# Down projections of four SwiGLU layers: one operand difference made inside the loop, another held in PSUM, and the low parts of the first output pair moved to VectorE

### What does this kernel compute?

```python
# first block, two layers of this form around a mixer
h = h + 0.5 * rmsnorm(swiglu(rmsnorm(h, gn[0]), ffn_w_in[i, 0], ffn_w_out[i, 0]), gn[1])
# second block, two layers of this form around a mixer
h = h + 0.5 * swiglu_2(rms_norm(h, ffn1_norm[l]), ffn1_w_gate[l], ffn1_w_up[l], ffn1_w_down[l])

def swiglu_2(x, w_gate, w_up, w_down):
    return (jax.nn.silu(x @ w_gate) * (x @ w_up)) @ w_down
```

### What was edited?

1. T1 = B12 - B11 was two operations of 1024 columns after the loop. It is now made in place, over B12, tile by tile in the first eight passes of the loop that follow the first, one operation of 256 columns (264 in the first layer) each. The hidden tiles are renumbered for it, so that the left blocks come first, and the weights are loaded in an order that fits.
2. In the layers of 512 tokens T2 is written to PSUM (four banks, two for each half). T3 is now T2 - B11, and T3, T4 and the low and high parts of T2 read it there. Half 0 of T2 and of T4 is made before the last hidden tile is done.
3. Every low part of the first pair, but that of A11, is made by VectorE; GpSimd made B11, B21, half of B22, A12, S3 and A22 before.
4. The units alternate between two PSUM banks in place of three. In all layers ScalarE copies a unit's result out of PSUM. In the third and fourth layer VectorE then adds them to the residual from SBUF, two tiles at a time (`merge`, four times).
5. Unit 1 now waits for the last hidden tile; it was unit 2 before.

```diff
+        def left_difference(st):
+            v.wait_ge(c_s["hid"], count(c_at["hid"] + NCONV + 1, st))
+            t1 = hid_half(st, 1, n)
+            v.tensor_tensor(t1, t1, hid_half(st, 0, n), ALU.subtract).then_inc(down_s["x_sum"], 1)
...
-                dve_x_sum(v, i, "T1", 0)
...
-                dve_x_sum(v, i, "T1", 1)
+            if left:
+                left_difference(prev)
...
-        hid_lo(3, 6)
+        hid_lo(3, 4)
+        dve_x_sum(v, i, "T2", 0)
+        hid_lo(4, 6)
+        dve_x_sum(v, i, "T4", 0)
         hidden(end)
...
+        if name == "T2" and n == SEQ:
+            return ps[:, 6 - 2 * p:8 - 2 * p, :].rearrange("p b (k t) -> p (b k) t", k=2)
...
-            ins = v.tensor_tensor(to, b22, b12, ALU.subtract)
+            ins = v.tensor_tensor(to, x_plain_part("T2", p, n), b11, ALU.subtract)
...
         def keep(j):
-            if i < 2:
-                act.wait_ge(unit_done, STARTED + u0 + j + 1)
-                act.activation(tile(ybuf, j, n), bank(down_bank(j, n), n), ACT.Copy).then_inc(s["kept"], 1)
+            act.wait_ge(unit_done, STARTED + u0 + j + 1)
+            act.activation(tile(ybuf, j, n), bank(down_bank(j, n), n), ACT.Copy).then_inc(s["kept"], 1)
...
     def down_bank(j, n):
-        return ((0, 4, 2) if n == TOK else (3, 4, 5))[j % 3]
+        return ((0, 2) if n == TOK else (3, 2))[j % 2]
...
-        def out(j):
+        def merge(d):
             if i >= 2:
-                v.wait_ge(unit_done, STARTED + u0 + j + 1)
-                y = tile(hT, j, n)
-                v.scalar_tensor_tensor(out=y, in0=bank(down_bank(j, n), n), scalar=0.5, in1=y, op0=ALU.mult, op1=ALU.add) \
-                 .then_inc(s["kept"], 1)
+                v.wait_ge(s["kept"], down_at[i]["kept"] + 2 * d + 2)
+                h = tiles_of(hT, 2 * d, n)
+                v.scalar_tensor_tensor(out=h, in0=tiles_of(ybuf, 2 * d, n), scalar=0.5, in1=h, op0=ALU.mult, op1=ALU.add) \
+                 .then_inc(s["post"], 1)
...
             if j == 1:
-                pe.wait_ge(*done(i, "gate", (None, NFAST - 1)))
-            if j == 2:
                 pe.wait_ge(hid_s, hid_at + KF)
-            if j >= 3:
-                pe.wait_ge(s["kept"], down_at[i]["kept"] + j - 2)
+            if j >= 2:
+                pe.wait_ge(s["kept"], down_at[i]["kept"] + j - 1)
```

More of the change, by code:

```diff
@@ L389, in link, with ff_of @@
         e.wait_ge(steps[name], step_count[name])
+    def ff_of(c):
+        return c + DOWN_CONV if c < DOWN_HALF else c - DOWN_HALF + NCONV if c < RIGHT else c + NCONV
     def load_ffn(sp, i):
@@ L415, in load_ffn @@
                     slot_read(sp, u)
-                load(u, g, q)
+                load(u, g, q if q < NCONV else ff_of(q - NCONV))
         for c in range(2, NFAST):
@@ L420, in load_ffn @@
             sp.wait_ge(*done(i, "lo_A12", (None, c - 2)))
-            load(u, 0, NCONV + c)
+            load(u, 0, ff_of(c))
             sp.wait_ge(*done(i, "lo_A22", (None, c - 2)))
-            load(u + 1, 1, NCONV + c)
+            load(u + 1, 1, ff_of(c))
         u0 += NU_UP
@@ L627, in unit @@
                 .then_inc(lo_done, 1)
[L629 to L634, removed]
         def lo(d, block):
@@ L644, in lo @@
                 ins.then_inc(s["lo_pool"], 1)
-        for j in range(5):
+        for j in range(KD):
             unit(j)
[L648 to L654, removed]
         lo(0, "A11")
[L656 to L659, removed]
         for d in (1, 2):
@@ L1558, in x_halves @@
         return xop_f[:, first:first + 2 * step].rearrange("p (a n) -> p a n", a=2)[:, :, 0:h]
-    CONV_HID = [KF - NCONV + 2 + q for q in range(NCONV)] + list(range(DOWN_CONV - NCONV))
-    LEFT, RIGHT = DOWN_CONV - NCONV, DOWN_CONV - NCONV + DOWN_HALF
+    CONV_HID = [KF - NCONV + 2 + q for q in range(NCONV)] + [DOWN_HALF + q for q in range(DOWN_CONV - NCONV)]
+    LEFT, RIGHT = 0, DOWN_HALF + DOWN_CONV - NCONV
     IN_HID = dict(B11=(LEFT, 0), B12=(LEFT, 1), B21=(RIGHT, 0), B22=(RIGHT, 1))
     X_SUMS = ["T1", "T2", "T3", "T4"]
+    X_SUM_MADE = [("T2", 0), ("T4", 0), ("T2", 1), ("T3", 0), ("T3", 1), ("T4", 1)]
     X_HI_MADE = ["T1", "B11", "T2", "B21", "T3", "B22", "T4"]
-    X_LO_DVE = [("T1", 0), ("T1", 1), ("T2", 0), ("T2", 1), ("T3", 0), ("T3", 1), ("B22", 1), ("T4", 0), ("T4", 1)]
-    X_LO_AFTER = dict(T1=["T2"], T2=["T4"], T3=[], T4=[], B11=["T1"], B21=["T4"], B22=["T2", "T3"])
+    X_LO_AFTER = dict(T1=[], T2=["T3", "T4"], T3=[], T4=[], B11=["T3"], B21=["T4"], B22=["T2"])
     X_HI_AT = dict(T1=(("xop", 8), ("xop", 10)), T2=(("xop", 16), ("xop", 18)), B11=(("xop", 20), ("xop", 22)),
-                   T3=(("hid", 20), ("hid", 22)), B22=(("xop", 0), ("xop", 2)), T4=(("xop", 4), ("hid", 0)))
+                   T3=(("hid", 20), ("hid", 22)), B22=(("xop", 0), ("xop", 2)), T4=(("xop", 4), ("hid", DOWN_HALF)))
     X_LO_AT = dict(T1=(("hid", 18), ("xop", 6)), T2=(("xop", 12), ("xop", 14)), T3=(("xop", 24), ("xop", 26)))
@@ L1579, in program @@
         + [["A11", "A12", "S2", "A22", "S3", "S1", "S4"]]
-    D_LO_DVE = [["S1", "S2", "S4"]] * 3 + [["S2", "S1", "S4"]]
-    LO_POOL = [("B11", 0), ("B11", 1), ("B21", 0), ("B21", 1), ("A11", 0), ("A12", 0), ("S3", 0), ("B22", 0), ("A22", 0)]
-    LO_POOL += [(block, d) for d in (1, 2) for block in ("A11", "A12", "S3", "A22")]
+    LO_DVE = [(x, p) for x in ("T1", "B11", "T2", "B21") for p in range(2)] + [("S1", 0), ("S2", 0)]
+    LO_DVE += [("A12", 0), ("T3", 0), ("T3", 1), ("S3", 0), ("B22", 0), ("B22", 1), ("S4", 0), ("A22", 0), ("T4", 0), ("T4", 1)]
+    LO_DVE += [("S1", 1), ("S2", 1), ("S4", 1), ("S1", 2), ("S2", 2), ("S4", 2), ("S2", 3), ("S1", 3), ("S4", 3)]
+    LO_POOL = [("A11", 0)] + [(block, d) for d in (1, 2) for block in ("A11", "A12", "S3", "A22")]
     LO_POOL += [(block, 3) for block in ("A11", "A12", "A22", "S3")]
@@ L1633, in x_plain_part @@
             return hid_part(hid_f, name, p, n)
+        if name == "T1":
+            return hid_part(hid_f, "B12", p, n)
+        if name == "T2" and n == SEQ:
+            return ps[:, 6 - 2 * p:8 - 2 * p, :].rearrange("p b (k t) -> p (b k) t", k=2)
         if name == "T4":
@@ L1639, in x_sum_made @@
     def x_sum_made(i, name, p):
-        return down_s["x_sum"], down_at[i]["x_sum"] + 2 * X_SUMS.index(name) + p + 1
+        if name == "T1":
+            return down_s["x_sum"], down_at[i]["x_sum"] + 4 * p + 4
+        return down_s["x_sum"], down_at[i]["x_sum"] + DOWN_HALF + X_SUM_MADE.index((name, p)) + 1
     def x_hi_made(i, name, p):
@@ L1645, in x_lo_made @@
     def x_lo_made(i, name, p):
-        if (name, p) in LO_POOL:
-            return down_s["lo_pool"], down_at[i]["lo_pool"] + LO_POOL.index((name, p)) + 1
-        return down_s["x_lo_dve"], down_at[i]["x_lo_dve"] + X_LO_DVE.index((name, p)) + 1
+        return down_s["lo_dve"], down_at[i]["lo_dve"] + LO_DVE.index((name, p)) + 1
     def x_place_free(e, i, name, p):
         end = (None, NFAST - 1)
+        if name == "T2":
+            e.wait_ge(*x_sum_made(i, "T3", p))
+            e.wait_ge(*x_sum_made(i, "T4", p))
         if name in ("T1", "T2", "B11"):
@@ L1655, in x_place_free @@
         elif name == "B21":
-            e.wait_ge(*x_sum_made(i, "T3", p))
+            e.wait_ge(*x_lo_made(i, "T1", p))
+            e.wait_ge(*x_sum_made(i, "T2", p))
         else:
@@ L1708, in down_post @@
     def down_post(i, d, name):
-        return down_s["post"], down_at[i]["post"] + 6 * d + D_POSTS[d].index(name) + 1
+        merged = 0 if i < 2 else d + 1
+        if name == "merge":
+            return down_s["post"], down_at[i]["post"] + 6 * d + merged
+        return down_s["post"], down_at[i]["post"] + 6 * d + merged + D_POSTS[d].index(name) + 1
     def down_bank(j, n):
-        return ((0, 4, 2) if n == TOK else (3, 4, 5))[j % 3]
+        return ((0, 2) if n == TOK else (3, 2))[j % 2]
     def down_banks(d):
@@ L2057, in dve_ffn @@
         body(start)
-        with v.Fori(0, NFAST // 2 - 1) as r:
-            body((r, 1))
-            body((r, 2))
+        with v.Fori(0, DOWN_HALF // 2) as r:
+            body((r, 1), True)
+            body((r, 2), True)
+        with v.Fori(0, NFAST // 2 - 1 - DOWN_HALF // 2) as r:
+            body((r, DOWN_HALF + 1))
+            body((r, DOWN_HALF + 2))
         end = (None, NFAST - 1)
@@ L2070, in dve_x_sum @@
         n, s, end = FFNS[i]["n"], down_s, (None, NFAST - 1)
-        b11, b12, b21, b22 = [hid_part(hid_f, b, p, n) for b in ("B11", "B12", "B21", "B22")]
+        b11, b21, b22 = [hid_part(hid_f, b, p, n) for b in ("B11", "B21", "B22")]
         to = x_plain_part(name, p, n)
[L2073 to L2077, removed]
         if name == "T2":
@@ L2080, in dve_x_sum @@
             v.wait_ge(*x_sum_made(i, "T1", p))
-            v.wait_ge(*done(i, "M2", end))
+            if n == TOK:
+                v.wait_ge(*done(i, "M2", end))
+            elif p == 0:
+                v.wait_ge(*done(i, "S3", end))
+                v.wait_ge(*done(i, "lo_S1", end))
```

(80 more changed lines are left out.)

18 lines of the change are left out of this document (9 added, 9 removed).

### What does the profiler show before the change?

The page is one execution under the profiler, slowest core; times in us unless marked ns, Lnnn a source line. Parts: engine busy times, 40 slices in busy tenths (PEclk is TensorE's granted clock), DMA queues, the critical chain, the costliest instruction groups (busy, mean ns, idle before and its releaser), DMA issues. The chain is left out here.

```text
span 2018.5 us, 38192 instructions
## 1 busy us (share of the span) xinstructions
PE 1934.3 (96%) x13945; PEld 1776.0 (88%) x13945; DVE 1487.6 (74%) x1892; ACT 1018.0 (50%) x1679; POOL 987.0 (49%) x553
## 2 busy tenths in 40 slices
PE   8999989999999999989999998899999999999898
PEld 8999989997779899979989997897775778999688
DVE  5876796785456977896787779777666548777966
ACT  5566644525225566644556664445245445666343
POOL 3455575634336455575635558454441043555743
PEclk9999999999999999999999999999999999999999
DMA  6233323322322233323323333243311032333232
GB/s 172 63 104 104 90 78 106 94 56 78 100 63 73 74 105 110 89 82 102 97 73 108 111 101 97 74 116 99 78 53 42 6 91 72 110 109 97 81 84 84
DMA packets 344603, 178.04 MB, mean 88 GB/s; under 512 B 18715, under 2 KB 340118, under 8 KB 344494
## 3 DMA queue, kind: packets, MB, share of 16 engines
q1 hardware_dynamic: 342640, 175.46, 30.6%
q10 hardware_dynamic: 1854, 1.07, 0.2%
HBM read 174.42 MB, written 2.10 MB: 87 GB/s over the span
## 5 line engine op out<-in xcount | busy, mean ns | idle before, releaser
L3374 PE MATMUL ps<-xop,whi 128*128 128x256 f32 (+1 forms) x4032 | 726.2, 283 | 16.9 <-issue 8.9
L3374 PEld LDWEIGHTS ps<-xop,whi 128*128 128x128 f32 x4032 | 623.7, 189 | 19.7 <-issue 10.9
L3374 PE MATMUL ps<-xop,wlo 128*128 128x256 f32 (+1 forms) x2016 | 569.4, 282 | 0.0
L533 POOL TENSOR_TENSOR wlo<-raw,whi 128x1024 fp32r<-128x1024 f32 x94 | 234.7, 2506 | 379.0 <-ACT whi L710 373.9
L592 POOL TENSOR_TENSOR wlo<-raw,whi 128x512 fp32r<-128x512 f32 x212 | 290.8, 1377 | 219.9 <-ACT whi L840 219.9
L3374 PEld LDWEIGHTS ps<-xop,wlo 128*128 128x128 f32 x2016 | 380.9, 189 | 0.0
L840 ACT ACTIVATE whi<-stage 128x512 fp32r<-128x512 f32 x216 | 136.6, 632 | 208.4 <-DVE stage L1934 130.0
L3312 PE MATMUL ps<-xop,whi 128*128 128x256 f32 (+1 forms) x896 | 220.9, 290 | 11.6 <-ACT ybuf L943 6.1
L3049 PE MATMUL ps<-xhi,whi 128*128 128x512 f32 (+2 forms) x624 | 211.0, 367 | 1.1 <-DVE xlo L1830 0.9
L3312 PE MATMUL ps<-hid_r,whi 128*128 128x256 f32 (+1 forms) x768 | 196.6, 290 | 15.0 <-DVE hT L2110 8.6
L3049 PE MATMUL ps<-xlo,whi 128*128 128x512 f32 (+2 forms) x624 | 204.6, 357 | 0.0
(11 more groups left out here) (458 smaller groups left out, 4133.8 us busy)
## 6 DMA issues: line engine op xcount, KB each, us to landing
raw<-in_ffn_w_in SPq DMA_DIRECT2D x88, 512.0 KB, 3.8
raw<-in_ffn_w_gate SPq DMA_DIRECT2D x44, 512.0 KB, 3.8
raw<-in_ffn_w_up SPq DMA_DIRECT2D x44, 512.0 KB, 3.8
raw<-in_ffn_w_out SPq DMA_DIRECT2D x32, 512.0 KB, 4.2
raw<-in_ffn_w_down SPq DMA_DIRECT2D x32, 512.0 KB, 4.4
raw<-in_a_w_in SPq DMA_DIRECT2D x24, 512.0 KB, 4.0
raw<-in_w_in SPq DMA_DIRECT2D x19, 512.0 KB, 3.9
raw<-in_ffn_w_out SPq DMA_DIRECT2D x16, 384.0 KB, 3.4
```

The source lines that it names most:

```text
L533: pool.tensor_tensor(wlo[:, u % SLOTS, :], raw[:, u % SLOTS, :], whi[:, u % SLOTS, :].bitcast(F32), ALU.subtract).then_inc(lo_done, 1)
L3374: ins = pe.matmul(ps[:, bank_, 0:h], w[l][:, k * P:(k + 1) * P], x[r][:, k * h:(k + 1) * h], start=start and k == 0 and q == 0, stop=k == ...
```

### How fast was the old version?

| | |
|---|---|
| time, median of 3 runs | 2018.33 us (2016.88 to 2023.79) |
| profiled execution: its own time, its span | 2020.32 us, 2018.5 us |
| TensorE (PE) busy | 1934.3 us, 96% of the span |
| VectorE (DVE) busy | 1487.6 us, 74% |
| ScalarE (ACT) busy | 1018.0 us, 50% |
| GpSimd (POOL) busy | 987.0 us, 49% |
| PE share of the chain that ended last | 26%; DVE 4%, issue 2%, ACT 2% |

### Faster or slower?

New time over old: 0.9852, so faster.

| | before | after |
|---|---|---|
| time, median | 2021.06 us (4 runs) | 1990.72 us (4 runs, 1989.73 to 1993.96) |
| ratio, 95% interval | | 0.9852 [0.9831, 0.9874] |
| profiled execution: its own time, its span | 2020.32, 2018.5 us | 1993.96, 1992.2 us |
| PE / DVE / ACT / POOL busy, us | 1934.3 / 1487.6 / 1018.0 / 987.0 | 1924.7 / 1455.2 / 1025.9 / 876.9 |
| mean granted clock of TensorE | 0.983 | 0.989 |

The change takes 30 us off (26.3 us between the two profiled spans). TensorE multiplies as much as before (13945 matmuls in both profiles), and of the 26.3 us, 9.6 are busy time of TensorE, which ran at a higher mean clock, and 16.7 are idle time; VectorE is busy for 32.4 us less, although it took over eight low parts a layer, and GpSimd for 110.1 us less.

A forecast was written before the change was run, and what follows sets the result against it. TensorE bounds the kernel but waits for VectorE where the change acts: 30 us of waits and 10 of clock go, 11 come, about 29 us less, taken as 27 for later merge waits; 1991 us, range 1976 to 2011.

The forecast's parts named there:

- The bank wait: Fourth layer: one TensorE wait of 5.28 us, a bank given back only after T3 and T4; goes as ScalarE frees banks.
- 30 of the 35.4 us of waits: Units and pairs, four layers: TensorE's waits for VectorE's additions, 14.9 + 10.7 + 9.8 us; 30 us of them go.
- 11 us would come: New costs: 10 us of longer waits in the first two units, 1 us for T1's operations in the loop.
- Later pairs may wait for the merges: Later pairs: TensorE may wait anew for VectorE's merges, so the gain is taken as 27 us, not 29.
- The first units wait 10 us more: First two units: T2 and T4 stand ahead of the last hidden tile; about 2.5 us a layer, 10 us.
- T2 in PSUM makes T3 cost 1.3 us: T3's two operations, 2.8 us each beside GpSimd, take about 1.3 us each with T2 in PSUM.
- T1 in the loop costs 0.7 us each at most, 1 us in all: Loop: T1's eight operations fit in VectorE's idle time, 34 us in 160; at most 0.7 us each, 1 us in all.
- About 10 us of clock come back: TensorE's granted clock: some 24 us at most lost over four stretches of the last passes and after; 10 us go.
- VectorE's extra work: Eight low parts and residual merges, about 10 us a layer, given back by shorter operations, T1 and eight dropped additions.
- The strongest counter-argument: Pairs 0 and 1: VectorE, with eight low parts in series, becomes the limit; some 10 us a layer, ending at 2030 us.

### Why was the prediction right, and which of its steps were not?

Forecast were 1991 us, 1976 to 2011, faster, as 27 us less than the 2018.33 us of three runs; measured were 1990.72 us beside 2021.06 us (four runs), ratio 0.9852 [0.9831, 0.9874]. The total came out, and the mechanism, TensorE waiting for VectorE where the change acts, was right. That the sum came out so well is in part luck: more waits went than forecast and more came, and the two errors made up for each other.

The main cause: before the change TensorE waited in the first output pair for a VectorE whose series of operations came late and in a bad order; the change removes most of those waits. In layers 1 and 2 the first pair had three waits of 2.71, 2.10 and 2.34 us, and of 3.40, 2.20 and 4.01 us; the changed kernel has one each, of 0.93 and 1.13 us. Over the four layers the waits in the first pair went from 26.0 to 4.4 us. Two things take them away:

- The order. With VectorE's order in that pair changed alone, and no operation added or removed, the kernel took 2003.8 us beside 2023.0 us, ratio 0.9910 [0.9881, 0.9940]: 19 us. The changed kernel has such an order too.
- VectorE comes earlier. It starts the first sum of the weights (S1) 29.2 to 31.8 us after the loop's end, where it was 35.3 to 36.5 us before, with the new order alone and with the new bank handling alone. No single part makes this: with T1 back after the loop, T2 back in SBUF or the low parts back on GpSimd it still was 29.7 to 32.5 us.

Step by step:

- **The bank wait was priced at its length, 14.9 us. Failed.** It did go, to nothing, but it was worth nothing by itself: with the bank handling changed alone, the kernel took 2022.93 us, ratio 1.0014 [0.9997, 1.0031]. TensorE reached the first pairs of layers 3 and 4 earlier and waited there 10.1 us more, because ScalarE's copy stood behind the high part of S1, and that waited 10.73 us for VectorE's sum in layer 4; another 7.5 us came in their later pairs, behind VectorE's merges. The units of layers 3 and 4 took 39.7 and 40.2 us after the change where they had taken 44.5 and 46.0; that VectorE's earlier arrival is what makes this count in the total is argued from these waits, and no run took the new bank handling out of the changed kernel.
- **The order inside the first pair was not priced at all. Failed by omission.** The forecast spoke of shorter operations and a PSUM operand. Of the two parts that were run alone, the order and the bank handling, the order has the effect: it puts additions of 0.4 us ahead of low parts that wait for ScalarE.
- **30 of the 35.4 us of waits would go. Too few, and on too small a base.** The base left out 6.1 us named as ScalarE's copy, which was the same VectorE lateness one step on. Of the 41.5 us with it, all but the 0.6 us in later pairs of layers 3 and 4 stood in the units and first pairs, and those went.
- **Against this, 11 us would come and 2 for the merges. Too little.** In their place stand 26.2 us: 10.5 for the additions in the later pairs of layers 3 and 4, 0.2 in those of layers 1 and 2, 4.4 for T4's low parts and 11.1 more in the first units. The waits listed fell by 15.3 us in all, from 43.7 (the 41.5 and 2.2 in the first units) to 28.4; the forecast's terms make 17.
- **Later pairs may wait for the merges: 2 us. Too small.** With three of the four merges left out the wait fell from 10.5 to 3.0 us and the pairs of layers 3 and 4 took 9.9 us less; the median was 1985.93 us, 4.8 us less, with an interval that overlaps. In layer 4 the pairs took 93.0 us after the change against 90.8 before.
- **The first units wait 10 us more. Right.** The waits of units 0 and 1 for the low parts and the last hidden tile went from 2.2 to 13.3 us, 11.1 more.
- **T2 in PSUM makes T3 cost 1.3 us. Right in the operation, of no weight in the time.** T3 took 1.2 us each in layer 4. But with T2 back in SBUF everywhere the kernel took 1992.05 us, 1.3 us more: T3's two took 4.02 us again, and in the changed kernel VectorE has 5.8 us of idle time ahead of the weights' first sum in that layer.
- **T1 in the loop costs 0.7 us each at most, 1 us in all. Right.** They take 0.41 us each, and TensorE is busy for 159.92 of 160 us there. The waits of TensorE named issue at the loop's end, which the forecast did not have, fell from 8.9 to 5.5 us; with T1 made after the loop again they were 9.1 us. The row is from the groups of VectorE by line in 160 us of the fourth layer's loop (busy us, mean ns, idle before):

```profile
L1996 DVE TENSOR_TENSOR hid_f<-hid_f x8 | 3.3, 409 | 0.0
```

- **About 10 us of clock come back. Right.** TensorE was busy for 9.6 us less with the same number of matmuls. By the mean granted clock it is 12.4 us: 1 - 0.983 of 2018.5 us is 34.3 us, 1 - 0.989 of 1992.2 us is 21.9 us.
- **VectorE's extra work, about 10 us a layer, would be given back. It was given back and more.** VectorE was busy for 32.4 us less. One reason is that the low parts cost it little: with them back on GpSimd, thirty-two operations fewer, it was busy for 1443.7 us in place of 1455.2, 11.5 us less.
- **The strongest counter-argument, that VectorE becomes the limit of pairs 0 and 1, did not come true for pair 0**: its low parts ran at 1.2 us each but for one of T4 (3.33 us in layer 1), because GpSimd was mostly silent. In the later pairs of layers 3 and 4 TensorE does wait for VectorE anew, 10.5 us.

What stays open: with the low parts given back to GpSimd alone the changed kernel took 1999.57 us, 9 us more, and the waits in its pairs are only 1.2 us longer. T1's move and T3's place inside the changed kernel each show 0.2% with intervals that overlap the changed kernel's. How the 11 us beyond the new order split between the low parts, the banks and the rest is not settled, since no two parts were undone together.

### What carries over to other kernels?

A wait is worth its length only if what comes next is ready: before a bank wait is priced, look at what the waiting engine will need right after it and when the busiest helper engine gets there. In a fixed series, put the short operation that frees another engine ahead of long ones that nobody needs yet, above all ahead of those that wait themselves; with nothing else changed this was worth 0.9% here, although 8.7 us of new waits came behind it. A wait whose named releaser is a quick copy should be followed back through that engine's own series.

### What did the runs show of the hardware?

Here a VectorE operation on two SBUF inputs took up to 2.8 times as long beside a busy GpSimd. The groups of VectorE by line in the first layer's units, 255 to 296 us of the kernel before and then 253 to 294 us of the changed one (work and count, busy us, mean ns, idle before):

```profile
L2139 DVE TENSOR_TENSOR xop<-xop_f,xop 128x1056 fp32r<-128x1056 f32 x3 | 10.3, 3490 | 0.0
```
```profile
L2151 DVE TENSOR_TENSOR xop<-xop_f,xop 128x1056 fp32r<-128x1056 f32 x2 | 4.1, 2072 | 0.0
...
L2151 DVE TENSOR_TENSOR xop<-hid_f,xop 128x1056 fp32r<-128x1056 f32 x1 | 1.2, 1247 | 0.0
```

The same size takes 3490, 2072 or 1247 ns, as GpSimd is at work nearly all the time, part of it or not at all. With one input in PSUM it is not slowed. T3's two operations in the fourth layer of the changed kernel, T2 in PSUM, with GpSimd beside them, and then both with T2 back in SBUF:

```profile
1860.79 2.35 DVE L2094 TENSOR_TENSOR xop_f<-ps,hid_f 128x1024 f32<-128x1024 f32 x2
```
```profile
1860.96 1.84 POOL L629 TENSOR_TENSOR wlo<-raw,whi 128x768 fp32r<-128x768 f32 x1 [3.69 <-ACT whi L919]
```
```profile
1862.28 4.02 DVE L2090 TENSOR_TENSOR xop_f<-xop_f,hid_f 128x1024 f32<-128x1024 f32 x2
```
```profile
1861.77 2.31 POOL L629 TENSOR_TENSOR wlo<-raw,whi 128x768 fp32r<-128x768 f32 x1 [3.02 <-ACT whi L919]
```

So thirty-two low parts more cost VectorE only 11.5 us of busy time, where 1.2 us each would be 39 us (an estimate): with them on GpSimd its other operations run longer. The Trainium skill, SBUF — State Buffer, section "SBUF: two separate sides", states that VectorE with two SBUF inputs and GpSimd share a port pair that one of them holds for a whole instruction. The traces agree: with the low parts back on GpSimd, a low part of VectorE that began 0.13 us after one of GpSimd took 3.40 us and ended 1.08 us after GpSimd's end, though it takes 1.22 us by itself, and the pair with T2 in PSUM was not held up. No run here isolates the lock.

Waits of 2 to 3 us cost TensorE more than their length here; one of 0.93 us did not. The first pair of the first layer, in windows of the kernel before, of the one with the new order alone, and of the changed one (columns as above, the granted clock after POOL's):

```profile
292.00:320.00 28.00, 23.14 (x148) 22.72 (x149) 21.01 (x17) 12.72 (x15) 13.67 (x5) 0.82 0.26 75
```
```profile
290.00:318.00 28.00, 24.87 (x178) 24.47 (x178) 25.87 (x19) 14.30 (x15) 13.49 (x5) 0.89 0.26 76
```
```profile
290.00:318.00 28.00, 27.07 (x223) 26.88 (x222) 23.89 (x24) 15.52 (x16) 4.80 (x2) 1.00 0.27 76
```

In the first stretch TensorE is idle for 4.86 us and the mean granted clock is 0.82, so about 5 us go to the clock on top (18% of 28 us, an estimate); in the second it is 3.13 us and 0.89, about 3 us on top. With one wait of 0.93 us the clock stays at 1.00, and 223 matmuls are done in the time that 148 took. In the kernel with the low parts back on GpSimd the matmuls behind the wait of 2.20 us started every 0.22 us at first and then every 0.12.
